# Attention outputs one more pair of rounds behind the transpositions, 24 convolution taps between the heads' scalings, and the layer norm's sums at the fifth gate unit

## What was changed

The outputs move from 8 to 10 rounds behind the scores, and the copies and subtractions of a finished pair of heads move with them. On VectorE, 8 taps are put ahead of the heads' norm at the start of v, and 2 taps after each of the 8 scalings; 10 taps that ran in two groups of 5 between the scalings are no longer there. The loop over the gate units keeps 6 taps per unit, but has 5 units in place of 7. The layer norm's sums move from the seventh to the fifth gate unit, and its SiLU on ScalarE from after the round of the last gate unit but one to one unit earlier.

```diff
-Y_SUM, Y_SQ, Y_OUT = MIX0 + 7, MIX0 + 8, MIX0 + 2 * GATES_FIRST
+Y_SUM, Y_SQ, Y_OUT = MIX0 + 5, MIX0 + 6, MIX0 + 2 * GATES_FIRST
+BEHIND = 4
@@ ScalarE
-                if r in (2 * TT, 4 * TT, 6 * TT):
-                    pair = r // (2 * TT) - 1
+                if r in [PAIR * k + BEHIND - 2 for k in range(1, TT)]:
+                    pair = r // PAIR - 1
...
-                if n == Y_OUT - 1:
+                if n == Y_OUT - 2:
                     for i in range(CC):
                         act.wait_ge(y_nrm, i + 1)
@@ VectorE
                 if n == V0:
-
+                    done = conv(done, 8)
                     dve.wait_ge(sq_used, 2 * DC)
...
                                                        ).then_inc(qkn_ok, 1)
-                if 4 <= n < MIX0 - 1:
+                        done = conv(done, 2)
+                if 4 <= n <= V0:
                     done = conv(done, 6 if n < V0 else 5)
...
-            for s in range(HEADS * TT + 3):
+            for s in range(HEADS * TT + 4):
...
-                if s >= PAIR + 9 and (s - 9) % PAIR == 0:
-                    o_lo((s - 9) // PAIR - 1)
+                if s >= PAIR + 11 and (s - 11) % PAIR == 0:
+                    o_lo((s - 11) // PAIR - 1)
...
-            split_unit(Y_SQ + 3, (Y_SQ + 3) % RING)
+            for n in range(Y_SQ + 3, Y_OUT + 1):
+                split_unit(n, n % RING)
             for i in range(CC):
                 lo_part(mix_lo[:, i, :], y[:, i, :], mix_hi[:, i, :])
+            split_unit(Y_OUT + 1, (Y_OUT + 1) % RING)
@@ TensorE
-            for s in range(0, HEADS * TT + LAG + 2, 2):
+            for s in range(0, HEADS * TT + LAG + BEHIND, 2):
                 for k in range(s, min(s + 2, HEADS * TT)):
                     score(k)
-                if s >= LAG + 2:
-                    outputs(s - LAG - 2)
+                if s >= LAG + BEHIND:
+                    outputs(s - LAG - BEHIND)
                 for r in range(max(s - LAG, 0), min(max(s - LAG + 2, 0), HEADS * TT)):
                     turned(r)
```

More of the change, by code:

```diff
@@ L1071, in o_lo @@
                 lo += 1
-            for s in range(HEADS * TT + 3):
+            for s in range(HEADS * TT + 4):
                 r = s - 3
-                if r >= 0:
+                if 0 <= r < HEADS * TT:
                     dve.wait_ge(e_ok, r + 1)
@@ L1137, in _ @@
                     ada_at += 1
-            assert ada_at == ADA_FIRST + WOUT0 - MIX0 and Y_SQ + 3 == Y_OUT + 1
+            assert ada_at == ADA_FIRST + WOUT0 - MIX0 and Y_SQ + 3 < Y_OUT
             for m in range(DC - 1):
```

## What the kernel has to compute

```python
u = a * sigmoid(b)                                   # convolution branch, 512 channels
y = depthwise_conv(u, conv_dw) + conv_b              # 31 taps, causal
y = silu(layer_norm(y, ln_g, ln_b))
y_conv = y @ w_conv_out
q, k = rms_norm(q, q_norm_g), rms_norm(k, k_norm_g)  # per head, 8 heads of 64
s = q @ k.T * 64 ** -0.5 + bias                      # chunks of 64, up to 8 chunks back
y_attn = (softmax(s) @ v) @ w_attn_out
merged = sigmoid(gl_conv) * y_conv + sigmoid(gl_attn) * y_attn
x = x + ga1 * (merged @ w_out)
x = x + ga2 * peer_ffn(modulated_norm(x))            # the long second part, not touched
```

## Where the time went without the edit

| what | us |
|---|---|
| time, median of 3 runs (lowest, highest) | 1677.44 (1674.1, 1681.88) |
| the profiled execution's own time | 1674.09 |
| its span | 1672.3 |
| TensorE busy in the span | 1602.8 (96%) |
| VectorE busy in the span | 1342.7 (80%) |
| output products of the attention, L1624, busy | 14.8 |
| transpositions of the attention, L1611, busy | 15.6 |
| scores of the attention, L1601, busy | 10.2 |

### One profiled run, no edit

The page is one execution under the profiler, slowest core; times in us unless marked ns, Lnnn a source line. Parts: engine busy times, 40 slices in busy tenths (PEclk is TensorE's granted clock), DMA queues, the critical chain, the costliest instruction groups (busy, mean ns, idle before and its releaser), DMA issues.

```text
span 1672.3 us, 24648 instructions
## 1 busy us (share of the span) xinstructions
PE 1602.8 (96%) x8407; PEld 1381.6 (83%) x8407; DVE 1342.7 (80%) x2543; ACT 640.1 (38%) x979; POOL 409.7 (24%) x341
## 2 busy tenths in 40 slices
PE   5999889999899999999989999999999999999998
PEld 2875466787688999999978888888888888888887
DVE  6895667877589999889857888888888888888875
ACT  4431654233534344454433333333333333333332
POOL 0000100111233500000144433433334334334320
PEclk8999889999899999999999999999999999999999
DMA  8421132766322557787899999999999999999982
GB/s 317 137 98 38 39 114 76 251 227 201 113 88 81 175 170 226 231 263 223 265 365 395 350 366 348 345 343 336 331 353 346 357 346 332 336 343 352 353 313 76
DMA packets 167867, 418.84 MB, mean 250 GB/s; under 512 B 12641, under 2 KB 78305, under 8 KB 167665
## 3 DMA queue, kind: packets, MB, share of 16 engines
q1 hardware_dynamic: 65696, 222.32, 36.4%
q0 software_dynamic: 42784, 156.26, 26.3%
q10 hardware_dynamic: 59312, 39.30, 7.3%
HBM read 375.89 MB, written 41.94 MB: 250 GB/s over the span
## 4 chain that ended last, share of the span: by engine, by line
PE 83%; DVE 6%; ACT 4%; DMA 3%; ACTq 2%; issue 1%; DVEq 0%
PE bank L1494 14%; PE bank L1496 14%; PE bank L1495 14%; PE bank L1774 11%; PE bank L1775 11%; PE bank L1773 10%; DMA a_scratch<-sb_scr 2%; ACTq L808 2%; DVE sb_w_lo L935 1%; DVE sb_scr L1026 1%; PE bank L1752 1%; ACT sb_w_hi L587 1%; ACT sb_scr L841 1%; DMA sb_stage<-v_dram 1%; PE bank L1517 1%
## 5 line engine op out<-in xcount | busy, mean ns | idle before, releaser
L587 ACT ACTIVATE sb_w_hi<-sb_stage 128x1024 fp32r<-128x1024 f32 x324 | 342.6, 1059 | 538.4 <-PE bank L1775 320.4
L935 DVE TENSOR_TENSOR sb_w_lo<-sb_stage,sb_w_hi 128x1024 fp32r<-128x1024 f32 x294 | 359.2, 1223 | 196.4 <-ACT sb_w_hi L587 195.6
L1494 PE MATMUL bank<-sb_act_hi,sb_w_hi 128*128 128x384 f32 (+1 forms) x1408 | 499.2, 355 | 3.9 <-DVE sb_w_lo L935 2.0
L1496 PE MATMUL bank<-sb_act_hi,sb_w_lo 128*128 128x384 f32 (+1 forms) x1408 | 492.8, 350 | 0.0
L1495 PE MATMUL bank<-sb_act_lo,sb_w_hi 128*128 128x384 f32 (+1 forms) x1408 | 492.4, 350 | 0.0
L1773 PE MATMUL bank<-sb_w_hi,sb_mix_hi 128*128 128x512 f32 x768 | 300.0, 391 | 4.5 <-DVE sb_mix_lo L1367 4.5
L1775 PE MATMUL bank<-sb_w_hi,sb_mix_lo 128*128 128x512 f32 x768 | 301.0, 392 | 0.0
L1774 PE MATMUL bank<-sb_w_lo,sb_mix_hi 128*128 128x512 f32 x768 | 300.9, 392 | 0.0
L1494 PEld LDWEIGHTS bank<-sb_act_hi,sb_w_hi 128*128 128x128 f32 x1408 | 264.4, 188 | 28.2 <-DVE sb_w_lo L935 5.4
L1495 PEld LDWEIGHTS bank<-sb_act_lo,sb_w_hi 128*128 128x128 f32 x1408 | 264.5, 188 | 17.4 <-issue 0.7
L1496 PEld LDWEIGHTS bank<-sb_act_hi,sb_w_lo 128*128 128x128 f32 x1408 | 264.3, 188 | 15.3
(11 more groups left out here) (224 smaller groups left out, 1822.6 us busy)
## 6 DMA issues: line engine op xcount, KB each, us to landing
sb_stage<-u_dram SPq DMA_DIRECT2D x128, 512.0 KB, 4.7
sb_stage<-v_dram SPq DMA_DIRECT2D x128, 512.0 KB, 5.2
sb_stage<-w_front_dram SPq DMA_DIRECT2D x68, 512.0 KB, 3.6
g_scratch<-sb_scr ACTq DMA_DIRECT2D x12, 2048.0 KB, 10.4
sb_scr<-g_scratch SPq DMA_DIRECT2D x32, 768.0 KB, 7.5
sb_scr<-w_ada_dram POOLq DMA_DIRECT2D x32, 512.0 KB, 4.4
a_scratch<-sb_scr ACTq DMA_DIRECT2D x64, 192.0 KB, 3.9
sb_scr<-a_scratch SPq DMA_DIRECT2D x16, 768.0 KB, 11.3
```

What stands on the lines that cost most here:

```text
L587: nc.scalar.activation(w_hi[:, slot, :], stage[:, slot, :], ACT.Copy).then_inc(w_round, 1)
L935: nc.vector.tensor_tensor(w_lo[:, slot, :], stage[:, slot, :], w_hi[:, slot, :].bitcast(F32), ALU.subtract).then_inc(w_split, 1)
L1494: nc.tensor.matmul(out, w_hi[:, slot, w], rhs_hi[:, dc, :], start=(i == 0), stop=False)
L1496: last = nc.tensor.matmul(out, w_lo[:, slot, w], rhs_hi[:, dc, :], start=False, stop=(i == len(dcs) - 1))
```

## Measured

The edit hardly moved the run time (-0.37%).

| | before | changed |
|---|---|---|
| time, median of 20 runs each | 1675.87 us | 1668.72 us |
| lowest and highest | 1673.29, 1681.88 | 1664.27, 1676.11 |
| ratio to before | | 0.9963, 95% interval 0.9952 to 0.9973 |
| the profiled execution's own time | 1674.09 us | 1664.27 us |
| span of the profiled execution | 1672.3 us | 1662.5 us |

The change makes the kernel 0.37% faster (0.27 to 0.48%), about 6 us; the two medians differ by 7.15 us. The profiled executions differ by 9.8 us. The one of the changed kernel is the fastest of its 20, the one of before is 1.8 us under its median, so the traces flatter the change, by 2.7 us against the medians. What they tell is where the time went in these two executions.

A forecast was written before the change was run, and what follows sets the result against it. TensorE was taken to bound the kernel, so its waits decide: 2.7 (v) - 6.5 (attention) - 5.7 (gate units) = -9.5 us, from 1677.4 to about 1668 us, expected between 1662 and 1675.

The forecast's parts named there:

- 2.7 us of new waiting at the first spread of v: Start of v: eight taps ahead of the head norm delay its reciprocal to near 148.7, stopping TensorE about 2.7 us.
- 6.5 us less waiting in attention: Attention: outputs one pair of rounds later find ScalarE's copies done; gain taken as 6.5 us.
- 3.9 us less before the first output unit: End of gate units: TensorE's 3.9 us wait for the low part of the layer norm's result goes.
- the 2 that were forecast: Before the first output unit: the low part is there some 2 us before it is needed.
- a bound of 9: Attention: VectorE's idle time caps the gain near 9 us.
- a term for it: Gate units: about 1.8 us, lost to the granted clock's drop to 0.91, go with the wait.
- Where the wait in attention would go: Attention: the copy wait moves to the second transposition, whose PSUM bank must be free; only outputs and first transposition hide it.
- The gate units: Gate units: a gain of 5.7 us, from 3.9 us of waiting and about 1.8 us of clock.
- no gain at the layer norm's sums: Gate units: the convolution ends about as close to the layer norm's sums as before, so no gain there.
- The eight taps at the start of v: Start of v: eight taps of 0.66 us, 5.3 us, ahead of the head norm's chain; a loss of about 2.7 us.
- A gain of over 0.5%: Whole kernel: faster by over 0.5%, chance 0.54; within 0.5% had 0.43, slower 0.03.

## Afterwards

### Why the prediction was right on the time and wrong in its parts

The time was forecast at 1668 us, and 1668.72 was measured. The main cause of the measured outcome is the outputs' distance in attention: with that edit alone the kernel took 1669.33 us, 0.9969 of before (0.9956 to 0.9981), and with everything but that edit 1675.81 us, 1.0001 of before (0.9987 to 1.0015).

- *The idle times.* Three were forecast, and all came out to a tenth: 2.7 us of new waiting at the first spread of v (2.65 measured), 6.5 us less waiting in attention (12.07 to 5.55 us), and 3.9 us less before the first output unit, with a margin of 1.5 us in place of the 2 that were forecast (the last low part ended at 285.0, the unit began at 286.5). The 6.5 us had been picked below a bound of 9 and not worked out, so that this one came out to a tenth is luck.
- *The clock, left out of two terms.* This is the step that failed. Only for the gate units did the sum hold a term for it (1.8 us; TensorE's busy time fell by 1.33, 0.19 up to the first output unit and 1.14 behind it). The prediction priced v at the wait alone, 2.7 us; v took 5.69 us longer, as the granted clock fell to 0.91 over the stage and the same matmuls took 3.04 us more. It priced attention at 6.5 us of waiting; attention took 9.13 us less, as fewer waits also meant less time at the lower clock (0.82 before, 0.89 after, 2.61 us of busy time; with the outputs' distance alone 0.89 and 2.75 us). The two omissions have opposite signs and nearly the same size, so the sum, -9.5 us forecast, agrees with the -9.8 us of the two traces by luck. In the clock itself the trace shows two rates: matmuls start 0.43 us apart behind the wait in v and 0.23 us apart from 157.14 us on. The Trainium skill, in "TensorE: Matmul & The Clock Gate", section "What's actually happening", says that "the default state is throttled, and activity releases the throttle" and that the gate has two rates; the trace agrees on the two rates, by these starts.
- *Where the wait in attention would go.* The prediction said that the wait for ScalarE's copy would move to the second transposition and pace it there, so that only a part is hidden. That held where the pipeline fills and empties, 4.0 us in four places. In the steady part the copy was finished by the time TensorE had done the outputs of an older pair and the first transposition, and no wait for it was left. The size was right, but by what remained at the two ends and not by the mechanism that was given: that the longer distance gains time in attention was right, where the rest of the wait stands was not.
- *The gate units.* Forecast -5.7 us, measured -4.96 up to the first output unit and -1.12 behind it. The forecast saw no gain at the layer norm's sums; in the profiled execution that wait fell from 1.10 to 0.24 us. It is not a firm gain: with the eight taps moved behind the norm, and nothing else different from the changed kernel, the wait there was 2.3 us. That is 2.03 us more than in the changed kernel, and by as much was the transfer late that VectorE's last taps hang on (6.48 us from issue to use against 4.45). With the outputs' distance alone the same transfer was late by 2.47 us, the wait rose by 2.47 to 3.57 us, and the stage took 71.15 us instead of 66.99. So the faster attention can lose part of its gain here, with the earlier layer norm as without it.
- *The eight taps at the start of v.* That they were a loss was right, and the stage shows it: with them moved behind the norm's reciprocal, v took 32.16 us again, as before the change. The kernel then took 1664.42 us, and 1664.32 us with six ahead and two behind (v 35.13 us). Against 1668.72 us that is a gain of some 4 us by medians, but the executions of each kernel spread over 9 to 12 us and overlap, so what the taps cost the whole kernel is not settled to a microsecond.
- *The runs moved less than the traces*, 0.37% or about 6 us, and 7.15 us by medians, against 9.5 us forecast. The forecast of 1668 us is nearer than that because it began at 1677.4 us, the median of three runs, where 20 runs gave 1675.87: luck again. A gain of over 0.5% was held the likeliest (0.54), and it did not come. The profiled execution of the changed kernel was the fastest of its 20. One place where executions differ was seen: the v stage, with the same code and the same wait (2.65 and 2.67 us), took 37.85 us in one and 41.21 in another, all of it clock. Whether this makes up the whole spread of 12 us is open, since the kernel with the eight taps behind the norm, which has no such wait, still ran from 1661 to 1672 us.

### What to carry to other kernels

A wait of TensorE can have two prices, the wait and the slow matmuls behind it: look for both, and for both as a gain when a wait goes. Where an engine must issue in order, put its oldest ready work between two steps that wait for each other; a consumer one pair of rounds later made the wait vanish in the steady part. Filler work for an idle engine belongs behind the chain that another engine waits for: thirteen taps behind the reciprocal were free in v, eight ahead of it cost that stage 5.69 and 9.05 us in two executions.

### What the runs showed of the hardware

The length of a wait alone did not tell what the clock would do behind it. Behind a wait of 1.35 us at the first spread the granted clock fell and 1.62 us were lost; behind 2.65 and 2.67 us, 3.04 and 6.37 us were. Ahead of the layer norm's sums, waits of 1.10 us (kernel before, up to 266.80) and 2.3 us (with the eight taps moved behind the norm, up to 247.94) passed without any fall, as the stretches with the wait and behind it show, before first:

```profile
264.00:268.00 4.00, 2.90 (x11) 1.75 (x10) 2.67 (x5) 1.54 (x2) 0.00 (x0) 1.00 0.18 52
268.00:272.00 4.00, 4.00 (x14) 2.31 (x13) 1.43 (x3) 0.02 (x1) 0.00 (x0) 1.00 0.20 80
```

```profile
244.00:248.00 4.00, 1.73 (x9) 1.11 (x7) 3.87 (x7) 1.54 (x2) 0.00 (x0) 1.00 0.46 131
248.00:252.00 4.00, 4.00 (x11) 2.00 (x12) 0.32 (x1) 0.00 (x0) 0.00 (x0) 1.00 0.40 131
```

A wait of 3.57 us at the same place, with the outputs' distance alone, was followed by a clock of 0.57 from 260 to 264 us.

One transfer of 512 KB, issued at the end of attention, took 4.4 to 4.6 us from its issue to its use in four kernels and 6.48 and 7.05 us in the two in which attention ended earliest (218.2 and 217.9 us into the span). In these two the DMA engines were still busy with weights when it was issued (a share of 0.89 and 0.88 in the microsecond from the issue on, 0.00 to 0.48 in the others). That fits, but no run set the two apart, so the cause is not shown.
